# One gather of U and V rows split into two, in a hybrid conv, pooling and PEER encoder

## The diff under test

A slot's gather becomes two indirect DMAs of 128 rows of 4096 bytes, out of the same table seen as twice as many half rows: index 2e for U and 2e + 1 for V. Each has its own semaphore. The U half of a buffer is gathered into again after the dot of its old slot, the V half after the V product. The dot waits for U alone, the V product for V. The special case of the very last slot goes away.

```diff
--- before.py
+++ after.py
@@ -129,9 +129,7 @@
         acts = sb("acts", [P, 64])
         gate_w = sb("gate_w", [P, 2, 32, 2])
         side = sb("side", [P, 2])
-        idx = sb("idx", [P, 2, 32], U32)
-
-        idx_single = sb("idx_single", [P, 2], U32)
+        idx = sb("idx", [P, 2, 2, 32], U32)
         wz = sb("wz", [P, NWZ, 2 * 64 - 1])
 
         top_v = sb("top_v", [P, 4, TOPK])
@@ -182,7 +180,8 @@
 
         inputs_in = sem("inputs_in")
         ring_full = [sem(f"ring_full{s}") for s in range(RING)]
-        gather_full = [sem(f"gather_full{b}") for b in range(GBUF)]
+        u_full = [sem(f"u_full{b}") for b in range(GBUF)]
+        v_full = [sem(f"v_full{b}") for b in range(GBUF)]
         w_mm = sem("w_mm")
         pool_mm = sem("pool_mm")
         group_copied = sem("group_copied")
@@ -227,8 +226,6 @@
         gate_mm = sem("gate_mm")
         idx_ready = sem("idx_ready")
         gate_w_ready = sem("gate_w_ready")
-        idx_single_ready = sem("idx_single_ready")
-        last_v_full = sem("last_v_full")
         sel_ready = sem("sel_ready")
         bc_mm = sem("bc_mm")
         dot_ready = sem("dot_ready")
@@ -408,7 +405,7 @@
                                    vecs[:, l * VL + V_PS:l * VL + V_PS + KD].unsqueeze(2).broadcast_to([P, KD, s]),
                                    ALU.mult).then_inc(gate_b_ready, 1)
 
-                last_slot = BEFORE[l] + TOKENS[l] - 1
+                row_halves = experts[l].rearrange("e (b n) -> (e b) n", b=2)
                 for i in range(TOKENS[l]):
                     n = BEFORE[l] + i
                     half, pair, _ = slot_of(l, i)
@@ -416,20 +413,18 @@
                         pool.wait_ge(idx_ready, 2 * l + half + 1)
                     if n >= GBUF:
 
+                        pool.wait_ge(dot_ready, n - GBUF + 1)
+                    pool.indirect_dma_start(
+                        gather[:, n % GBUF, 0:D], None, row_halves,
+                        bass.IndirectOffsetOnAxis(ap=idx[:, 0, half, pair:pair + 1],
+                                                  axis=0)).then_inc(u_full[n % GBUF], 16)
+                    if n >= GBUF:
+
                         pool.wait_ge(v_mm, n - GBUF + 1)
-                    if l < DEPTH - 1 or n < last_slot:
-                        pool.indirect_dma_start(
-                            gather[:, n % GBUF, :], None, experts[l][:, :],
-                            bass.IndirectOffsetOnAxis(ap=idx[:, half, pair:pair + 1],
-                                                      axis=0)).then_inc(gather_full[n % GBUF], 16)
-                        continue
-
-                    singles = experts[l].rearrange("e (b n) -> (e b) n", b=2)
-                    pool.wait_ge(idx_single_ready, 1)
-                    for b, full in enumerate((gather_full[n % GBUF], last_v_full)):
-                        pool.indirect_dma_start(
-                            gather[:, n % GBUF, b * D:(b + 1) * D], None, singles,
-                            bass.IndirectOffsetOnAxis(ap=idx_single[:, b:b + 1], axis=0)).then_inc(full, 16)
+                    pool.indirect_dma_start(
+                        gather[:, n % GBUF, D:2 * D], None, row_halves,
+                        bass.IndirectOffsetOnAxis(ap=idx[:, 1, half, pair:pair + 1],
+                                                  axis=0)).then_inc(v_full[n % GBUF], 16)
 
         @block.scalar
         def _(act):
@@ -748,8 +743,11 @@
                 def take_idx(half):
 
                     dve.wait_ge(picks_mm, 2 * l + half + 1)
-                    dve.tensor_copy(idx[:, half, 0:PAIRS[l]],
-                                    ps[:, PICK_BANK, half * 32:half * 32 + PAIRS[l]]).then_inc(idx_ready, 1)
+                    for b in range(2):
+                        last = dve.tensor_scalar(idx[:, b, half, 0:PAIRS[l]],
+                                                 ps[:, PICK_BANK, half * 32:half * 32 + PAIRS[l]], 2.0, float(b),
+                                                 ALU.mult, ALU.add)
+                    last.then_inc(idx_ready, 1)
 
                 def take_gate(half):
 
@@ -810,12 +808,6 @@
                     dve.drain()
                     dve.reciprocal(total_r[:, 0:hg], total[:, 0:hg])
                     take_idx(half)
-                    if l == DEPTH - 1 and half == 1:
-                        for b in range(2):
-                            last = dve.tensor_scalar(idx_single[:, b:b + 1],
-                                                     ps[:, PICK_BANK, 32 + PAIRS[l] - 1:32 + PAIRS[l]], 2.0, float(b),
-                                                     ALU.mult, ALU.add)
-                        last.then_inc(idx_single_ready, 1)
                     dve.drain()
                     dve.tensor_tensor(shares[:, here].rearrange("p (h k) -> p h k", k=TOPK), by_head,
                                       total_r[:, 0:hg].unsqueeze(2).broadcast_to([P, hg, TOPK]), ALU.mult)
@@ -834,7 +826,7 @@
 
                 for i in range(TOKENS[l]):
                     n = BEFORE[l] + i
-                    dve.wait_ge(gather_full[n % GBUF], gathers_done(n))
+                    dve.wait_ge(u_full[n % GBUF], gathers_done(n))
                     dve.wait_ge(bc_mm, n + 1)
                     dve.drain()
                     dve.scalar_tensor_tensor(
@@ -1096,9 +1088,7 @@
                             ada_step(chunk)
 
                     pe.wait_ge(wz_ready, n + 1)
-                    if n == sum(TOKENS) - 1:
-
-                        pe.wait_ge(last_v_full, 16)
+                    pe.wait_ge(v_full[n % GBUF], gathers_done(n))
                     for q in range(GROUPS[l]):
                         width = D // GROUPS[l]
                         last = pe.matmul(ps[q * s:(q + 1) * s, V_BANK, 0:width], wz[:, n % NWZ, 63 - col:63 - col + s],
```

## The program it belongs to

```python
def block(ht):                                     # T frames, D = 1024
    q = (ht @ wq).reshape(T, 8, 2, 128)
    s = jnp.einsum("thpk,hpnk->thpn", q, keys)
    sv, si = lax.top_k(s, 16)
    cand = sv[:, :, 0, :, None] + sv[:, :, 1, None, :]
    cv, ci = lax.top_k(cand.reshape(T, 8, 256), 16)
    expert = i1 * 128 + i2                         # from si and ci
    gw = jax.nn.softmax(cv, axis=-1)
    u_sel = u_tab[expert]                          # 8 x 16 rows of 1024 f32 a frame
    v_sel = v_tab[expert]
    act = jax.nn.gelu(jnp.einsum("thkd,td->thk", u_sel, ht), approximate=False)
    return jnp.einsum("thk,thkd->td", gw * act, v_sel)
```

## Where the time went without the edit

| | us |
|---|---|
| time, median of 3 runs (lowest, highest) | 699.91 (699.78, 701.05) |
| the profiled execution's own time | 700.16 |
| its span, slowest core (all cores) | 698.4 (692.0 to 698.4) |
| TensorE matmul busy | 460.6 (66%) |
| VectorE busy | 269.2 (39%) |
| ScalarE busy | 132.3 (19%) |
| GpSimd busy | 112.9 (16%) |
| DMA, mean rate over the span | 330 GB/s, 230.15 MB |
| chain that ended last | DMA 62%, PE 23%, DVE 7% |
| ... of that, the gathers and the weight ring | 40% and 18% |

### One profiled run, no edit

How to read it: one execution, slowest core, us unless ns; L and a number is a source line. 1 busy time by engine, 2 the same in 40 slices (tenths; PEclk the granted TensorE clock), 3 DMA queues, 4 the chain that set the end, 5 groups by cost and what they waited for, 6 DMA issues and landing times.

```text
span 698.4 us, 6993 instructions; the slowest of 8 cores (692.0 to 698.4 us)
## 1 busy us (share of the span) xinstructions
PE 460.6 (66%) x2514; PEld 166.9 (24%) x2514; DVE 269.2 (39%) x585; ACT 132.3 (19%) x437; POOL 112.9 (16%) x147
## 2 busy tenths in 40 slices
PE   0579999775931657656776675558985463676764
PEld 0223333231421112111221221113333122231221
DVE  0023793213198223332233323334392217544433
ACT  0201113301011111111111211213135102222222
POOL 1000005000012211222122221310022003223320
PEclk9978888666775787798568977998997675695555
DMA  8999999999999999999999999998999999999994
GB/s 252 342 340 339 344 332 337 346 339 342 336 341 334 344 337 337 339 339 335 335 344 333 339 337 336 341 328 278 336 340 346 342 323 328 331 344 343 331 337 153
DMA packets 32297, 230.15 MB, mean 330 GB/s; under 512 B 3716, under 2 KB 3972, under 8 KB 4488
## 3 DMA queue, kind: packets, MB, share of 16 engines
q1 hardware_dynamic: 18008, 130.17, 54.8%
q0 software_dynamic: 13680, 98.57, 41.9%
q10 hardware_dynamic: 576, 0.97, 0.6%
HBM read 229.57 MB, written 0.13 MB: 329 GB/s over the span
## 4 chain that ended last, share of the span: by engine, by line
DMA 62%; PE 23%; DVE 7%; issue 3%; ACT 2%; DVEq 1%; SPq 1%; POOL 0%; ACTq 0%; POOLq 0%
DMA gather<-in_experts,idx 40%; DMA ring<-in_weights 18%; PE ps L937 12%; PE ps L1104 4%; PE ps L898 3%; DMA inv<-in_inv 3%; DVE product L840 2%; PE ps L1083 1%; PE ps L952 1%; ACT wz L571 1%; SPq L345 1%; DVE red L619 1%; ACT acts L564 0%; POOL gather L421 0%; PE ps L1025 0%
## 5 line engine op out<-in xcount | busy, mean ns | idle before, releaser
L840 DVE SCALAR_TENSOR_TENSOR product<-gather,ps 128x1024 f32<-128x1024 f32 x94 | 114.8, 1221 | 228.1 <-DMA gather<-in_experts,idx 214.6
L1104 PE MATMUL ps<-gather,wz 128*32 128x256 f32 (+1 forms) x504 | 117.5, 675 | 118.8 <-ACT wz L571 118.5
L937 PE MATMUL ps<-ring,gather 128*32 128x256 f32 (+2 forms) x768 | 165.0, 598 | 25.0 <-DMA ring<-in_weights 14.5
L421 POOL DMA_INDIRECT gather<-in_experts,idx x93 | 87.6, 942 | 396.1 <-PE ps L1104 252.2
L1083 PE MATMUL ps<-h_rows,sel 128*128 128x512 f32 x188 | 89.0, 566 | 0.0
L937 PEld LDWEIGHTS ps<-ring,gather 128*32 128x32 f32 (+2 forms) x768 | 56.0, 150 | 120.9 <-issue 96.1
L564 ACT ACTIVATE acts<-dots 128x1 f32<-128x1 f32 x94 | 19.1, 203 | 283.9 <-DVE product L840 283.9
L898 PE MATMUL ps<-ring,c_act 128*32 128x256 f32 x768 | 62.1, 466 | 2.3 <-DMA ring<-in_weights 2.2
L1104 PEld LDWEIGHTS ps<-gather,wz 128*32 128x32 f32 (+1 forms) x504 | 20.4, 145 | 169.9 <-ACT wz L571 167.6
L1083 PEld LDWEIGHTS ps<-h_rows,sel 128*128 128x128 f32 x188 | 37.5, 247 | 76.7 <-ACT sel L551 41.8
L484 ACT ACTIVATE rows_sb<-ps 128x512 f32<-128x512 f32 (+2 forms) x21 | 12.3, 587 | 168.0 <-PE ps L937 163.1
(11 more groups left out here) (138 smaller groups left out, 225.2 us busy)
## 6 DMA issues: line engine op xcount, KB each, us to landing
ring<-in_weights SPq DMA_DIRECT2D x124, 1024.0 KB, 32.2
gather<-in_experts,idx POOLq DMA_INDIRECT x93, 17.0
vecs<-in_vectors ACTq DMA_DIRECT2D x1, 400.0 KB, 8.9
x_t<-in_x ACTq DMA_DIRECT2D x1, 376.0 KB, 13.4
inv<-in_inv ACTq DMA_DIRECT2D x1, 128.0 KB, 19.6
out_x<-gather SPq DMA_DIRECT2D x1, 128.0 KB, 1.8
mask<-in_mask ACTq DMA_DIRECT2D x1, 47.0 KB, 16.5
gather<-in_experts,idx_single POOLq DMA_INDIRECT x2, 15.0
```

Of the source, the lines that this page charges most:

```text
L421: pool.indirect_dma_start(gather[:, n % GBUF, :], None, experts[l][:, :], bass.IndirectOffsetOnAxis(ap=idx[:, half, pair:pair + 1], axis=0 ...
L840: dve.scalar_tensor_tensor(product[:, 0, :].rearrange("p (b n) -> p b n", b=2), gather[:, n % GBUF, 0:D].rearrange("p (b n) -> p b n", b=2 ...
L937: last = pe.matmul(ps[part * count:(part + 1) * count, bank, 0:width], src[:, k, at_:at_ + count], ring[:, slot, w:w + width], start=(k == 0),
L1104: last = pe.matmul(ps[q * s:(q + 1) * s, V_BANK, 0:width], wz[:, n % NWZ, 63 - col:63 - col + s], gather[:, n % GBUF, D + q * width:D + (q ...
```

## Expected

The prediction took the sixteen DMA engines as the bound where the change acts. From 699.9 us it took 1.5 at layer 0's end and 1.5 at the very end, then added 0.5 for more gathers: 697.4 us, range 694.5 to 702.5.

## Measured

Change in run time: +1.7%.

The changed kernel takes 711.48 us (median; 711.10 to 712.38), the kernel before 700.01 us in the same runs. The ratio is 1.0166, 95% interval 1.0154 to 1.0178. By the medians it is 11.5 us slower, where 2.5 us less was forecast. The cores' spans were 692.0 to 698.4 us before and are 704.7 to 709.4 us now.

What follows compares the result with a forecast made beforehand.

Steps and rivals of the forecast that it cites:

- Small rows look no dearer: Last two half-row gathers: 1.02 MB in 3.5 us at 81.8%, 356 GB/s per full share, so 4096-byte rows cost no more.
- The term of 0.5 us: Whole kernel: 0.5 us added for 93 more gathers, with rows of 4096 bytes and more finishing packets.
- The rival: All DMA engines: fixed cost of some 42 ns a packet, 35 us; a fifth real gives about 704; slower 0.23.
- the forecast gains: Ends of layer 0 and of the kernel: 3.0 us less in all, from 699.9 to 696.9.
- 1.5 us at the end of layer 0: Last dot of layer 0: U landing half a row sooner takes some 1.5 us out of the 2.4 us hole.
- 1.5 us at the very end: Slot before the last: its U half a row sooner spares two dots in series, another 1.5 us.
- a buffer that is free sooner buys nothing: Steady loop: DMA engines are full, the gathers' queue 98% busy, so a buffer freed earlier gains nothing.
- The index arithmetic is small: Index computation for half rows: its changed arithmetic is hidden and adds no time.
- GpSimd's doubled issues are hidden: GpSimd's gather issues: twice as many, 0.94 us each against 3 us a slot, hidden.

## Review

### Why the prediction was wrong

**The main cause.** The kernel's DMA engines are full nearly throughout (680.6 us of engine time in a mean span of 695.6), and the change makes the same bytes cost more of their time. The change made the kernel 1.66% slower (1.54 to 1.78). With only the half rows put in, and the waits and the order of the kernel before, it was already 1.80% slower (1.49 to 2.11). By the packets' records two half rows take 401.8 ns where a whole one took 388.9; 11,904 rows over 16 engines make 9.6 us, completion packets another 0.8 us, and the gathers' engine time did grow by 10.5 us (293.3 to 303.8). With the weight stream cut into half rows instead, and the gathers untouched, the kernel was 3.46% slower (3.10 to 3.82), 12.7 us of it DMA engine time: halved packets cost in another queue too. What holds the packets open under load, at 389 ns on average where the quiet ones take 309, no run here tells.

**How it divides.** A second DMA for each slot, tiny and with all rows whole, cost 5.0 us (3.5 to 6.5) by itself. Half rows with their second DMA cost 1.8%, 12.6 us on a time of 700 (11.1 us by the medians), so some 7.6 us, more than half, are left for the halved packets. The 9 ns that two halves take over a whole in quiet would make 6.7 us for 11,904 rows. The division is an estimate: it takes the tiny DMA's price for that of a second DMA of 128 half rows, and it is a difference of measurements on two chips, uncertain by 1.5 and 2.2 us, so the halved packets' part may be 5 to 10 us. The sum is shown, the shares are not. Why the data packets took 3.3 us more of engine time beside the tiny ones stays open.

**"Small rows look no dearer": this step failed, and it decided the sign.** The prediction read a rate of 356 GB/s per full share off the 3.5 us in which the last two half-row gathers ran, against 344 for whole rows. But in that stretch the queue was 82% busy and other cores had begun to end. In the changed kernel, too, the last 256 half rows took 174 ns on average, and the half rows ahead of them 201 ns. So the comparison mixed the size of the packets with the load, and the lighter load hid the size. The term of 0.5 us, set down for packets and completions, was 9.1 us net in engine time (10.5 more for the gathers, 1.4 less for the weights), out of 11.4 us by which the mean span grew. What would have settled it stood in the trace of before: medians of 309 ns for 8192 bytes and 159 ns for 4096. The Trainium skill's page "DMA: Bandwidth & Descriptors" says in its "Specifications" that transfers of at least 512 B run at line rate; by that rule alone halves of 4096 bytes would have been free, and the measurement decides: they were 3.3% dearer. Its section "Why small descriptors are slow (HBM only)" puts a fixed overhead on every packet, and the trace agrees that there is one, 9 ns for one more packet in quiet.

**The rival was named and rated too low.** The prediction's counter-case was a fixed cost of each packet, 42 ns read off the input queue, of which a fifth might be real: 704 us with the forecast gains kept. A fifth is 8 ns, about the quiet cost. It missed in two sizes: the cost under load is 13 ns, and no gain came to set against it. The range, up to 702.5 us, did not hold the rival's own time. The rival's 704 us was nearest the measured 711.5, but through 42 ns read off another queue and a fifth that was guessed.

**1.5 us at the end of layer 0: not there.** The prediction let the last dot of layer 0 start half a row's time earlier and counted that as 1.5 us less idle time of the DMA engines. The dot did come earlier: the last dot of layer 0 started at 480.7 us (mean of the cores) in the changed kernel, and at 482.4 in the one that has half rows but a dot that waits for both halves. Yet layer 1's first gather was issued at 591.0 us in the one and 590.9 in the other. The dot's finish does not end the hole in the DMA. What ends it is the refill of the weight ring, which waits for TensorE to use ring chunks from slot 59 of 62 on, in its own order of work, behind V products that need their slots landed. In the kernel before, on its slowest core, SyncE's issue came right after such a step. The two windows of 1 us show the DMA share at 0.25 and then at 0.91: the hole was over before the last dot started, at 475.83 us. The last two lines are TensorE's last ring step ahead of the last V product of layer 0, and that product:

```profile
471.19 1.07 PE L898 MATMUL ps<-ring,c_act 128*32 128x256 f32 x16
...
472.32 27.51 SPq L345 DMA_DIRECT2D ring<-in_weights  x13
...
473.00:474.00 1.00, 1.00 (x5) 0.21 (x2) 0.65 (x1) 0.00 (x0) 0.00 (x0) 1.00 0.25 106
474.00:475.00 1.00, 1.00 (x14) 0.46 (x17) 0.58 (x2) 0.32 (x2) 0.00 (x0) 1.00 0.91 197
...
477.32 1.93 PE L898 MATMUL ps<-ring,c_act 128*32 128x256 f32 x32
...
479.19 1.08 PE L1104 MATMUL ps<-gather,wz 128*64 128x512 f32 x4
```

These two lines show a second fault of the step. The prediction took 1.88 us from dot to V product, which is the row of layer 1. At the end of layer 0 it was 3.36 us (475.83 to 479.19), because TensorE ran the ring step in between. On all eight cores of the kernel before, TensorE had no pause from the V product before the last to the last one, 2.87 us later. An earlier last dot could not have moved that product.

In the changed kernel the step was later, with the slots, and the hole longer, a DMA share of 0.73 instead of 0.84 over 15 us (idle 3.0 us instead of 1.7 from 460 to 500 us, mean of the cores):

```profile
478.99 1.19 PE L890 MATMUL ps<-ring,c_act 128*32 128x256 f32 x16
...
480.25 19.53 SPq L342 DMA_DIRECT2D ring<-in_weights  x10
```

These lines are of the slowest core. There the granted clock was 0.50 (1.2 GHz) from 476 to 479 us, after TensorE had stood idle for 2.1 us, and one V product took 1.97 us instead of 1.08; a part of this core's longer hole is that. With only the last slot of layer 0 split the time stayed where it was (a ratio of 1.0003, 0.9988 to 1.0019). The prediction took the last wait of the layer for the one that holds the DMA, and did not ask what issues the next transfer.

**1.5 us at the very end: not there either.** The last slot was already split before, and its chain from dot to V product takes 1.88 us before and 1.89 us after. The prediction had the last two U halves land a half row's time apart, so that the dots need not queue. In the changed kernel the last dot still waited 1.27 us for its half and started 2.50 us behind the dot before it, where in the kernel before the two were 1.32 us apart. The queue is only 55% busy from 696 to 703 us, and the DMA share falls step by step. I read this as engines that run dry one by one, so that a half queued first does not land a half row's time ahead; no run tested it.

**What held, and what is open.** In the steady loop a buffer that is free sooner buys nothing while the DMA engines are full: with U fetched again only after the V product the changed kernel took 710.86 us instead of 711.48, with overlapping intervals of the ratio to the kernel before (1.0129 to 1.0183, 1.0154 to 1.0178). The index arithmetic is small: two more conversions, of 0.18 us each. That GpSimd's doubled issues are hidden is not shown. They did not stretch the slots by GpSimd's own time (28% busy), but GpSimd holds 3% of the chain that ended last instead of 0%, and no run separates the issues from the second DMA's packets.

### What to carry to other kernels

Where DMA engines are full, count packets as well as bytes: read the packet's time at each size, in stretches of equal load, and multiply the difference by the number of packets over 16 engines, before anything is said of overlap. In this case that sum gives 6.7 us from the quiet times alone. Finer semaphores and buffers that come free sooner help only if a DMA engine is idle and waits for exactly that event; look for what issues the next transfer at the hole, not for the last wait of the computation, and take the time from dot to product at the place in question. If a transfer is split for the sake of a tail, split only the last one, and first see that the tail's DMA waits on it.

### What the runs showed of the hardware

- A completion packet and a data packet of 32 bytes each held a DMA engine for 9 ns, and two packets of 4096 bytes held it 9 ns longer than one of 8192 in quiet, 13 ns in the gathers under load. On the weight stream, from another queue and at fixed addresses, it was 19.5 ns (2 x 201.4 against 383.3).
- Splitting the weight stream, 15,872 more data packets and 124 more DMAs, cost 3.5%. Part of the packets' cost was given back: the gathers' whole rows became faster meanwhile, 379.3 instead of 388.9 ns.
- Gathers that each write 64 of the 128 partitions made the same 8192-byte packets take 530 ns instead of 389, and the kernel 19 to 21% longer. The Trainium skill's page "DMA: Bandwidth & Descriptors", section "The descriptor swizzle", gives each engine of a 128-partition transfer a port of SBUF of its own, which fits with a transfer to 64 partitions finding fewer ports. No run here tells ports from another limit of half the partitions.
- GpSimd took 0.94 us for the issue of one gather of 128 rows, whether of 8192 or 4096 bytes, and 0.87 us for one of 16 rows of 32 bytes.
